# One output projection computed from split parts in three float32r passes instead of one float32 pass

## The diff under test

EO1's two units are no longer in the list of whole ones, so ScalarE and VectorE split them, ahead of XQ0's in the ring. EO1 is computed by `gemm`. The mixed rows, which EO0 still needs whole in `a_full`, are also copied from PSUM as `mix_hi`, and `mix_lo` is made from the two. On ScalarE the splits of EO1 stand where those of XQ00's and XQ01's first units stood, and these come behind the last copy of the mixed rows; on VectorE the same, with the split of XQ01's first unit behind the residual of EO0.

```diff
-WHOLE = ("ga", "gg", "q", "g", "EO0", "EO1")
+WHOLE = ("ga", "gg", "q", "g", "EO0")
...
+        mix_hi, mix_lo = (nc.alloc_sbuf_tensor_at(name, [P, KT, P], F32R, offset=arena_at + 4 * KT * P * n)
+                          for n, name in enumerate(("mix_hi", "mix_lo")))
...
+            mixed_rows = (lambda k: mix_hi[:, k]), (lambda k: mix_lo[:, k])
...
# TensorE
-            direct("EO1", 0, both, units=(0,), fold=False)
+            gemm("EO1", 0, mixed_rows, halves("mix_lo_ready"), units=(0,))
             norm_turn(1, 0)
-            direct("EO1", 0, both, units=(1,), fold=False)
+            gemm("EO1", 0, mixed_rows, halves("mix_lo_ready"), units=(1,))
             cross_attention_0()
...
# ScalarE
-            hi_through("XQ00", 0)
+            hi_through("EO1", 0)
 
             def mixed(half):
                 act.wait_ge(s("mix_ps"), half + 1)
                 copy(a_full[:, 4 * half:4 * half + 4], by_head(aux_ps[half][:, :])).then_inc(s("mix_ready"), 1)
+
+            def mixed_hi(half):
+                copy(mix_hi[:, 4 * half:4 * half + 4], by_head(aux_ps[half][:, :])).then_inc(s("mix_hi_ready"), 1)
 
             act.wait_ge(s("ln_squared"), 1)
             mixed(0)
             act.wait_ge(s("conv_normed"), 1)
             nc.scalar.activation(conv_tanh, conv_mix, ACT.Tanh).then_inc(s("conv_tanh"), 1)
-            hi_through("XQ01", 0)
+            mixed_hi(0)
+            hi_through("EO1", 1)
             mem_value(0, 0)
             mem_value(0, 1)
             mixed(1)
+            mixed_hi(1)
+            hi_through("XQ00", 0)
+            hi_through("XQ01", 0)
...
# VectorE
-            lo_through("XQ00", 0)
+            lo_through("EO1", 0)
             dve.wait_ge(s("ln_root"), 1)
...
             stt(conv_mix, conv_tanh, 1.0, conv_mix, ALU.add, ALU.mult).then_inc(s("conv_mix_ready"), 1)
-            lo_through("XQ01", 0)
+
+            def mixed_lo(half):
+                dve.wait_ge(s("mix_hi_ready"), half + 1)
+                k = slice(4 * half, 4 * half + 4)
+                tt(mix_lo[:, k], a_full[:, k], mix_hi[:, k].bitcast(F32), ALU.subtract).then_inc(s("mix_lo_ready"), 1)
+
+            mixed_lo(0)
+            lo_through("EO1")
+            mixed_lo(1)
+            lo_through("XQ00", 0)
...
             residual("EO", 0)
+            lo_through("XQ01", 0)
             norm_lo(1, 0)
             lo_through("XQ00", 1)
             residual("EO", 1)
```

## The program it belongs to

```python
# layer 0 (x: 512 x 1024)
h = rmsnorm(x, norm_mix[0])
z = h @ even_w_in[0]
q, fz, iv, g, ga, gg = jnp.split(z, EVEN_SPLITS, axis=-1)
o_a = hgrn2_mixer(q, fz, iv, g, ...)                     # 512 columns
o_b = conformer_conv(ga, gg, conv_w, conv_b, ln_g, ln_b)  # 512 columns
mix = jnp.concatenate([o_a, o_b], axis=-1) @ even_w_out[0]   # EO: 1024 x 1024, in halves EO0, EO1
x = x + mix
# cross-attention; its queries are XQ0, in halves XQ00, XQ01
x = x + memory_cross_attention(rmsnorm(x, norm_xattn[0]), memn, w_q, w_kv, w_o)
x = x + swiglu_ffn(rmsnorm(x, norm_ffn[0]), w_in, w_out)
```

## Where the time went without the edit

| what | value |
|---|---|
| time, median of 3 runs (lowest to highest) | 454.77 us (454.55 to 454.84) |
| the profiled execution's own time | 452.98 us |
| its span, slowest core (all cores) | 451.4 us (449.5 to 451.4) |
| PE busy | 438.0 us (97%) |
| PEld busy | 332.3 us (74%) |
| DVE busy | 256.2 us (57%) |
| ACT busy | 220.4 us (49%) |
| POOL busy | 29.2 us (6%) |
| HBM traffic over the span | 302 GB/s |
| chain that ended last | PE 75%, DMA 9%, DVE 7%, issue 4%, ACT 3% |

### Its profile

The page is one execution under the profiler, slowest core; times in us unless marked ns, Lnnn a source line. Parts: engine busy times, 40 slices in busy tenths (PEclk is TensorE's granted clock), DMA queues, the critical chain, the costliest instruction groups (busy, mean ns, idle before and its releaser), DMA issues.

```text
span 451.4 us, 7871 instructions; the slowest of 8 cores (449.5 to 451.4 us)
## 1 busy us (share of the span) xinstructions
PE 438.0 (97%) x2727; PEld 332.3 (74%) x2727; DVE 256.2 (57%) x390; ACT 220.4 (49%) x330; POOL 29.2 (6%) x30
## 2 busy tenths in 40 slices
PE   8999999999999999999999999999999899999994
PEld 8889988679985588887888888845564675666662
DVE  3856799999986566688999979422320101100001
ACT  4884886732436366669877768224413211211100
POOL 0010204213100000000000000010100000000000
PEclk9999999999999999999999999999999999999999
DMA  6899998897479997899989999999999989999980
GB/s 182 238 335 347 332 346 274 246 343 240 171 203 314 352 343 271 290 304 334 347 285 324 327 338 334 340 343 346 346 349 320 341 300 324 330 351 341 345 296 24
DMA packets 21366, 136.75 MB, mean 303 GB/s; under 512 B 2376, under 2 KB 3144, under 8 KB 5840
## 3 DMA queue, kind: packets, MB, share of 16 engines
q1 hardware_dynamic: 21184, 136.12, 90.5%
q10 hardware_dynamic: 144, 0.13, 0.1%
HBM read 135.97 MB, written 0.26 MB: 302 GB/s over the span
## 4 chain that ended last, share of the span: by engine, by line
PE 75%; DMA 9%; DVE 7%; issue 4%; ACT 3%; POOLq 0%; DVEq 0%; SPq 0%; POOL 0%; ACTq 0%
PE gemm_ps L658 21%; PE gemm_ps L637 9%; PE gemm_ps L639 9%; PE gemm_ps L638 9%; DMA w_raw<-in_stream 7%; PE gemm_ps L662 5%; PE aux_ps L590 4%; DMA w_extra<-in_stream 2%; DVE conv_y L1777 2%; PE gemm_ps L632 2%; PE gemm_ps L633 2%; PE aux_ps L753 2%; PE gemm_ps L634 2%; PE aux_ps L1031 2%; PE gemm_ps L689 2%
## 5 line engine op out<-in xcount | busy, mean ns | idle before, releaser
L469 DVE TENSOR_TENSOR w_low<-w_raw,w_hi 128x2048 fp32r<-128x2048 f32 (+2 forms) x39 | 82.6, 2124 | 14.7 <-ACT w_hi L460 14.6
L460 ACT ACTIVATE w_hi<-w_raw 128x2048 fp32r<-128x2048 f32 (+2 forms) x39 | 69.0, 1781 | 14.5 <-DMA w_raw<-in_stream 10.1
L637 PE MATMUL gemm_ps<-w_hi,a_hi 128*128 128x512 f32 x120 | 48.8, 407 | 0.9 <-DVE w_extra_low L469 0.7
L639 PE MATMUL gemm_ps<-w_hi,a_lo 128*128 128x512 f32 x120 | 47.0, 392 | 0.0
L658 PE MATMUL gemm_ps<-w_raw,a_full 128*64 128x256 f32 x368 | 43.8, 384 | 0.0
L469 DVE TENSOR_TENSOR w_extra_low<-w_extra,w_hi 128x2048 fp32r<-128x2048 f32 (+1 forms) x18 | 39.0, 2169 | 4.6 <-ACT w_hi L460 4.6
L1777 DVE SCALAR_TENSOR_TENSOR conv_y<-arena,vec,conv_y 128x128 f32<-128x128 f32 x120 | 37.4, 388 | 0.1
L658 PEld LDWEIGHTS gemm_ps<-w_raw,a_full 128*64 128x64 f32 x368 | 25.0, 137 | 14.1 <-issue 2.5
L460 ACT ACTIVATE w_hi<-w_extra 128x2048 fp32r<-128x2048 f32 (+1 forms) x18 | 32.7, 1820 | 3.3 <-PE gemm_ps L639 3.3
L2139 POOL TENSOR_TENSOR stat<-stat,minus_half 128x1 f32<-128x1 f32 (+2 forms) x11 | 11.2, 1016 | 352.2 <-DVE stat L1921 161.3
L637 PEld LDWEIGHTS gemm_ps<-w_hi,a_hi 128*128 128x128 f32 x120 | 22.5, 188 | 6.7 <-issue 2.4
(11 more groups left out here) (267 smaller groups left out, 830.5 us busy)
## 6 DMA issues: line engine op xcount, KB each, us to landing
w_raw<-in_stream SPq DMA_DIRECT2D x73, 1024.0 KB, 12.7
w_extra<-in_stream SPq DMA_DIRECT2D x35, 1024.0 KB, 11.0
w_late<-in_stream SPq DMA_DIRECT2D x12, 1024.0 KB, 21.4
w_raw<-in_stream SPq DMA_DIRECT2D x4, 512.0 KB, 12.2
xt_raw<-in_x_feat SPq DMA_DIRECT2D x3, 512.0 KB, 9.6
w_extra<-in_stream SPq DMA_DIRECT2D x3, 512.0 KB, 6.7
mem_tok<-in_mem SPq DMA_DIRECT2D x1, 1024.0 KB, 27.0
xt_raw<-in_x_feat SPq DMA_DIRECT2D x2, 256.0 KB, 3.9
```

What stands on the lines that cost most here:

```text
L460: nc.scalar.activation(w_hi[:, pair, 0:kt], home(u)[:, 0:kt], ACT.Copy).then_inc(w_hi_ready, 1)
L469: nc.vector.tensor_tensor(low(u)[:, 0:kt], home(u)[:, 0:kt], w_hi[:, pair, 0:kt].bitcast(F32), ALU.subtract).then_inc(w_lo_ready, 1)
L637: nc.tensor.matmul(o, hi(k), w_hi[:, slot, n], start=first, stop=False)
L639: mm = nc.tensor.matmul(o, lo(k), w_hi[:, slot, n], start=False, stop=last)
```

## Measured

Run time stayed within half a per cent, up by 0.27%.

| what | before | after |
|---|---|---|
| time, median of 12 runs each, same chip | 454.81 us | 456.09 us |
| ratio after to before, 95% interval | | 1.0027 (1.0016 to 1.0038) |
| the profiled execution's own time | 452.98 us | 455.64 us |
| span of the slowest core, core 2 | 451.4 us | 454.1 us |
| PE, DVE, ACT busy on it | 438.0, 256.2, 220.4 us | 437.8, 261.7, 225.4 us |

The account below looks back on a forecast made before the run. The prediction took TensorE, never idle between 128 and 203 us, to bound the stretch around EO1. It summed -1.4 + 0.5 + 1.1 + 0.2 to +0.4 us, giving 455.2 us, in the range 454.2 to 456.1.

Parts of the forecast that it names:

- TensorE bounds the stretch: Around EO1: TensorE shows no idle time between 128 and 203 us, so its gains or losses reach the end nearly whole.
- The gain is 1.4 us: EO1's eight tiles: three float32r passes take 0.68 to 0.69 us against about 0.87 per whole tile, about 1.4 us less.
- EO0 waits 0.5 us for `a_full`: At EO0's fifth tile: the added `mix_hi` copy on ScalarE delays `a_full`'s second half by about 0.5 to 0.6 us.
- The second loss: Between EO1 and XQ00: `a_hi` copies wait behind XQ00's second unit's split; XQ00 begins about 155.1, EO1 ends about 154.0.
- Residual and second half of the rows cost 0.2 us more: VectorE's residual of EO1 and the second half of the rows, behind one more split, cost about 0.2 us again.
- The sum is +0.4 us: Whole change: -1.4 + 0.5 + 1.1 + 0.2 = +0.4 us, with nothing idle behind it to absorb that.
- Within 0.2%: Whole kernel's time stays within 0.2% of before, chance 0.68; faster by over 0.2% 0.12, slower by over 0.2% 0.20.
- Transfers, released by TensorE, shift with it: Behind the stretch: transfers are released by TensorE and so shift with the sum of +0.4 us.

## Review

### Why the prediction was right on the time, and which step missed

The kernel became slower by 0.0027 (0.0016 to 0.0038), 1.3 us, because ScalarE's and VectorE's work around EO1 holds TensorE up for longer than the three passes save. The main cause is one place in ScalarE's order: the copies that make `a_hi` stand behind the split of XQ00's second unit, which waits for a slot of the ring until TensorE has used EO1's first unit. With only those copies put ahead of that split, the stretch from EO0's first matmul to V01's first fell from 27.8 us to 26.8 us on every core, that of the kernel before, and the ratio to before from 1.0020 (1.0010 to 1.0029) to 1.0007 (0.9996 to 1.0019). These intervals overlap, so it is the stretch that shows the cause. With the added copy of the mixed rows also moved behind `a_full`, the stretch was 26.4 us and the ratio 0.9992 (0.9979 to 1.0005).

Point by point:

- *TensorE bounds the stretch, and what it gains or loses reaches the end.* Right: the stretch grew by 0.94 us in the mean of the cores and, when the changed kernel was run again, by 0.97 us; the time grew by 1.28 and 0.90 us. Nothing behind it absorbed the loss.
- *The gain is 1.4 us.* Right: from the end of EO0 to the end of EO1 it takes 7.31 us before (147.58 to 154.89) and 5.94 us after (147.34 to 153.28), transposes included, so 1.37 us less, and 1.3 us less on EO1's tiles alone. A float32r pass takes 0.23 us and a whole float32 tile 0.86 us, 3.7 times that. The Trainium skill, page FP8 and Floating Point Precision, section TensorE Precision Notes, says that true FP32 takes four passes through the array; by that rule three of four passes would save a quarter, an estimated 1.7 us of EO1's 6.9. The trace shows less, 1.3 us.
- *EO0 waits 0.5 us for `a_full`, behind the added copy.* Right: 0.47 us, gone when the copy was moved; EO0 took 0.49 us longer from its start to its end.
- *The second loss, `a_hi` behind the split, brings XQ00 1.1 us behind EO1's end.* The mechanism was right and its size was the step that missed: it is 1.75 us (153.28 to 155.03). The forecast added up the durations on this chain and left out the handovers between the engines. The split behind EO1's first unit began 0.28 us later after EO0's start than forecast: the record of the pass that released it ended at 150.25, and the split began at 150.35. And `a_lo` began 1.57 us after `a_hi` began and not 1.1. Of those 0.47 us, about 0.11 is the plain handover and about 0.34 a longer one that this `a_lo` did not have before. (The copies began 0.1 us before the split's record ended, which takes that much back.) The longer one depends on where the instruction stands in VectorE's program: with four tiny instructions more on ScalarE and four on VectorE the kernel before had it too (1.62 us from start to start), and with four more on VectorE alone the changed kernel lost it (1.22 us).
- *Residual and second half of the rows cost 0.2 us more.* Wrong, by nearly its whole size: from XQ00's start to V01's first pass core 2 takes 12.07 us, against 12.04 from EO1's end (154.89) before. Such a loss shows only where XQ00 starts early: with the `a_hi` copies ahead of the split it takes 12.5 us, with a wait of 0.2 us for the residual of EO1 in it.
- *The sum is +0.4 us.* With the measured terms it is -1.37 + 0.49 + 1.75 + 0.03 = +0.90 us, the growth of the stretch on core 2. The forecast time, 455.2 us, was 0.9 us low. The range, to 456.1 us, held the measured 456.09 us by 0.01 us only: that was luck and doesn't confirm the sum. "Within 0.2%" was the wrong favourite, as the loss came to 0.27%.
- *Transfers, released by TensorE, shift with it.* When the changed kernel was run again, no core waited for a unit at the end. In the first profile of the changed kernel core 2 waited three times, for 1.7 us in all; the other profile of the same kernel has none of it, and of the three kernels with parts moved one has it, on one core, for 0.4 us. Also, EO0 began at 139.2 us in the mean of the cores in the first profile of the changed kernel, at 138.8 in the other and at 138.6 in that of the kernel before. Whether the change makes such executions more frequent, and whether this makes up the 0.4 us between the first rise of the time, 1.28 us, and the second, 0.90 us, whose intervals overlap, stays open.

The Trainium skill, page TensorE: Matmul & The Clock Gate, section "Architectural detail: the array is 16× 32×32, not 1× 128×128", says that ScalarE's and VectorE's queues are strictly first in, first out. The traces agree: the transposes ended at about 150.7 us, the split ahead of the copies ran from 150.35 to 152.27, and the copies began at 152.18, as it ended.

### What to carry to other kernels

Moving a product to split operands adds users to a ring of slots: for each later split, work out which product now frees its slot, and look at what stands behind that split on the same in-order engine. Put copies on the path from one product to the next ahead of splits that still have slack; here one exchanged pair of lines was worth 1.0 us of the stretch, most of a gain of 1.37. When a gain is this small, also count each handover between engines (0.11 us here) in the chain.

### What the runs showed of the hardware

A handover between engines can be longer by about 0.3 us for no reason that lies in the work. The same `a_lo`, released by the same `a_hi`, started 1.25 us after it in the kernel before and 1.57 to 1.61 us in the changed kernel and its three variants with parts moved. Four instructions of 128x1 added on each of ScalarE and VectorE brought it into the kernel before, 1.61 to 1.62, and four on VectorE alone took it out of the changed kernel, 1.22 to 1.23, each time on all eight cores. What all the traces with it share is the place: with waits counted, 443 instructions of VectorE stand ahead of this `a_lo`, against 435 and 451 in the two kernels without it. ScalarE's copy near 195 us behaves alike, 0.70 us behind the start of its transposes before, with 307 instructions of ScalarE ahead of it, and 0.98 us in the changed kernels, with 315. A wait of TensorE further on shrank (1.13 to 0.84 us near 353 us), so that from V01's start to V10's both kernels took 198.7 to 198.9 us.

The Trainium skill, page Runtime: NRT & Kernel Launch, section Instruction fetch mechanics, says that an engine's instructions are refilled in blocks of 256 and that crossing a block costs little that isn't hidden. The cost found here, about 0.3 us, stands at fixed places of an engine's program, as block ends would. The traces also hold single 8 KB transfers of the instruction queue, and one of them moves with the place: it starts 3.3 to 4.7 us behind `a_lo` in the kernels with the change and the long handover and 2.5 to 3.8 us behind it in the padded kernel before, but 5.0 to 6.3 us behind it in the kernel before and 0.8 to 2.2 us ahead of it where the long handover is gone. This fits an end of a block at `a_lo`, but the trace does not say for which engine such a transfer is, so that isn't shown.
